# Expert stages: half and quarter tile reloads, one comparison for the first one-hot, transposes inside scatter or gather

## What was changed

- The reloads of slots 0 and 3 in the first step go in quarters (each as soon as TensorE has read it) instead of halves, and wait for the ranks of the experts (`placed_ready`) and no longer for the count of steps (`route_ready`); slots 1, 4, 2 and 5 are reloaded in halves, the first half while the tile is still being read.
- Tiles 6 and 7 (ups) of step 5 and later come in halves, both first halves ahead of both second ones, and the second half of the ups waits for the second halves.
- The first one-hot is made by one comparison over 64 places for each expert, instead of a comparison over 128 places for each choice and an addition.
- The four transposes stand between the two halves of the scatter (in the first step, of the gather), and ScalarE's copy of their result waits for a semaphore of their own.

```diff
             def step(p, ranges, gates, ups, downs, first=False, split=False, halves=None, last=False):
...
+                        if g == 1 and k == 4 and halves is not None:
+                            for s, _ in tiles:
+                                pe.wait_ge(moe_half[l][s], halves * 16)
                         mm = spread_over(ranges, w, 8, g, xe, k, slice(0, 512), k == 0, k == KC - 1)
-                        if first and g == 0 and k == 3:
-                            mm.then_inc(M["four_gates"], 1)
+                        if first and k in ((1, 3, 5), (3,))[g]:
+                            mm.then_inc(M["four_read"], 1)
...
                 if not first:
                     pe.wait_ge(M["y_low"], p + 1)
                     pe.wait_ge(M["oht"], p + 1)
-                    scatter().then_inc(M["pe"], 1)
+                    scatter(range(4))
+                else:
+                    pe.wait_ge(M["onehot"], p + 2)
+                    pe.wait_ge(M["silu"], p + 1)
+                    gather(range(4))
                 pe.wait_ge(M["hidden"], p + 1)
...
                     mm = pe.transpose(psum[:, 2, f * P:(f + 1) * P], hs[:, f * P:(f + 1) * P], const("ident"))
-                mm.then_inc(M["pe"], 1)
-                if not last:
-                    pe.wait_ge(M["onehot"], p + 2)
-                    gather()
+                mm.then_inc(M["hs_turned"], 1)
+                if first:
+                    gather(range(4, KC)).then_inc(M["pe"], 2)
+                else:
+                    scatter(range(4, KC)).then_inc(M["pe"], 2)
+                    if not last:
+                        pe.wait_ge(M["onehot"], p + 2)
+                        gather(range(KC)).then_inc(M["pe"], 1)
                 pe.wait_ge(M["turned"], p + 1)
...
+                    if first and x == 3:
+                        mm.then_inc(M["four_read"], 1)
```

The reloads, in the order of SyncE:

```diff
+            sp.wait_ge(placed_ready, l + 1)
+            a = ranked(3)
+            for x in range(3):
+                sp.wait_ge(moe[l]["four_read"], x + 1)
+                quarter(0, of_expert(a, 0), x, moe_half[l][0])
+                quarter(3, of_expert(a, 1), x, moe_half[l][3])
+            read_by(1, 0)
+            quarter(0, of_expert(a, 0), 3, moe_w[l][0])
+            quarter(3, of_expert(a, 1), 3, moe_w[l][3])
             sp.wait_ge(route_ready, l + 1)
             extra = sp.value_load(pairs_i[0:1, 0:1], min_val=0, max_val=PAIRS - STEPS)
-            a = ranked(3)
-            sp.wait_ge(moe[l]["four_gates"], 1)
-            half(0, of_expert(a, 0), 0, moe_half[l][0])
-            half(3, of_expert(a, 1), 0, moe_half[l][3])
-            read_by(1, 0)
-            half(0, of_expert(a, 0), 1, moe_w[l][0])
             sp.wait_ge(psum_full, uses["slotw", l]["full"])
             load_pieces(l, A["w_expert"][l, 10, :, :], PIECES[2:3])
-            half(3, of_expert(a, 1), 1, moe_w[l][3])
+            sp.wait_ge(moe[l]["four_read"], 4)
+            half(1, A["w_expert"][l, 8, :, :], 0, moe_first[l])
+            half(4, A["w_expert"][l, 11, :, :], 0, moe_first[l])
             read_by(1, 1)
-            load_tile(1, 8)
-            load_tile(4, 11)
+            half(1, A["w_expert"][l, 8, :, :], 1, moe_w[l][1])
+            half(4, A["w_expert"][l, 11, :, :], 1, moe_w[l][4])
+            b = ranked(0)
+            sp.wait_ge(moe[l]["four_read"], 5)
+            half(2, of_expert(a, 2), 0, moe_first[l])
+            half(5, of_expert(b, 0), 0, moe_first[l])
             read_by(1, 2)
-            load_ranked(2, a, 2)
-            b = ranked(0)
-            load_ranked(5, b, 0)
+            half(2, of_expert(a, 2), 1, moe_w[l][2])
+            half(5, of_expert(b, 0), 1, moe_w[l][5])
...
-            load_ranked(6, c, 1)
-            load_ranked(7, d, 1)
+            half(6, of_expert(c, 1), 0, moe_w[l][6])
+            half(7, of_expert(d, 1), 0, moe_w[l][7])
+            half(6, of_expert(c, 1), 1, moe_half[l][6])
+            half(7, of_expert(d, 1), 1, moe_half[l][7])
...
                     sp.wait_ge(moe[l]["pe"], p * 6 + pe_read[w])
-                    if w < 2:
-                        for x in range(2):
-                            load_ranked(((0, 3), (6, 7))[w][x], e[x], w)
+                    if w == 0:
+                        for x, s in enumerate((0, 3)):
+                            load_ranked(s, e[x], 0)
                     else:
                         for y, done in enumerate((moe_w[l], moe_half[l])):
-                            for x, s in enumerate((4, 5)):
-                                half(s, of_expert(e[x], 2), y, done[s])
+                            for x, s in enumerate(((6, 7), (4, 5))[w - 1]):
+                                half(s, of_expert(e[x], w), y, done[s])
```

The first one-hot, on VectorE:

```diff
+            v.tensor_tensor(chosen, m16[:, 0, :, 0:2], m16[:, 1, :, 0:2], ALU.add)
...
-            link(v.tensor_tensor(early_at, m16[:, :, :, 0:2], early.unsqueeze(1).to_broadcast([P, 2, 2, 2]), ALU.mult))
-            link(v.tensor_reduce(early_row.rearrange("p t k -> p k t"), early_at, AX.X, ALU.add))
-            link(v.scalar_tensor_tensor(out=eq4, in0=iota, scalar=1.0, in1=flat(early_row).unsqueeze(2).to_broadcast([P, 4, P]),
-                                        op0=ALU.add, op1=ALU.is_equal))
-            by_k = eq4.rearrange("p (t k) s -> p t k s", t=2)
-            v.tensor_tensor(oh, by_k[:, :, 0, :], by_k[:, :, 1, :], ALU.add).then_inc(M["onehot"], 1)
+            link(v.tensor_tensor(early, early, chosen, ALU.mult))
+            v.scalar_tensor_tensor(out=oh.rearrange("p t (e s) -> p (t e) s", e=2),
+                                   in0=const("iota").rearrange("p (e s) -> p e s", e=2).unsqueeze(1).to_broadcast([P, 2, 2, HALF]),
+                                   scalar=1.0, in1=early.unsqueeze(3).to_broadcast([P, 2, 2, HALF]),
+                                   op0=ALU.add, op1=ALU.is_equal).then_inc(M["onehot"], 1)
```

More of the change, by code:

```diff
@@ L817, in program @@
     early = area(4, 2, 2)
-    early_at = area(8, 2, 2, 2)
-    early_row = area(4, 2, 2)
+    chosen = area(4, 2, 2)
     w128 = area(4, 2, 2)
@@ L925, in program @@
     sel_ready, route_ready, item_ready = sem("sel_ready"), sem("route_ready"), sem("item_ready")
+    placed_ready = sem("placed_ready")
     rows_in, slotw_in = sem("rows_in"), sem("slotw_in")
@@ L928, in program @@
                 ("pe", "onehot", "xe_act", "xe_dve", "oht", "silu", "hidden", "turned", "y_high", "y_low",
-                 "chain", "half", "four_gates", "kept"))
+                 "chain", "half", "four_read", "kept", "hs_turned"))
            for l in range(2)]
     moe_w = [[sem(f"moe{l}_w{s}") for s in range(SLOTS + 4)] for l in range(2)]
-    moe_half = [{s: sem(f"moe{l}_half{s}") for s in (0, 3, 4, 5)} for l in range(2)]
+    moe_half = [{s: sem(f"moe{l}_half{s}") for s in (0, 3, 4, 5, 6, 7)} for l in range(2)]
+    moe_first = [sem(f"moe{l}_first") for l in range(2)]
     out_ready, out_saved = sem("out_ready"), sem("out_saved")
@@ L1086, in half, with quarter @@
                 sp.dma_start(expert_slot(s)[:, cols], src[:, cols]).then_inc(done, 16)
+            def quarter(s, src, x, done):
+                cols = slice(x * TILE // 4, (x + 1) * TILE // 4)
+                sp.dma_start(expert_slot(s)[:, cols], src[:, cols]).then_inc(done, 16)
             def of_expert(e, w):
@@ L1851, in experts, with scatter @@
             keep_tokens(3).then_inc(M["kept"], 1)
-            def scatter():
-                for c in range(KC):
+            def scatter(chunks):
+                for c in chunks:
                     for part in (yel, yeh):
@@ L1868, in last_scatter, with gather @@
                         mm.then_inc(psum_full, 1)
-            def gather(first=False):
-                for c in range(KC):
+            def gather(chunks):
+                for c in chunks:
                     for tt in range(2):
@@ L1875, in gather @@
                                        oh[:, tt, :], start=(tt == 0), stop=(tt == 1))
-                    if first and c == 3:
-                        mm.then_inc(M["half"], 1)
-                mm.then_inc(M["pe"], 5 if first else 1)
+                return mm
             HALVES = ((0, HALF, 0), (HALF, P, 1))
@@ L1894, in experts @@
             pe.wait_ge(M["onehot"], 1)
-            gather(True)
+            gather(range(4)).then_inc(M["half"], 1)
+            gather(range(4, KC)).then_inc(M["pe"], 5)
             def late_routing():
@@ L1909, in late_routing, with step @@
                 mm.then_inc(psum_full, 1)
-            def step(p, ranges, gates, ups, downs, first=False, split=False, downs_split=None, last=False):
+            def step(p, ranges, gates, ups, downs, first=False, split=False, halves=None, last=False):
                 pe.wait_ge(M["xe_act"], p + 1)
@@ L1917, in step @@
                         if split and s in (0, 3):
-                            pe.wait_ge(moe_half[l][s], 16)
+                            pe.wait_ge(moe_half[l][s], 48)
```

(14 more changed lines are left out.)

## The computation

```python
g_val, g_idx = lax.top_k(softmax(t @ w_rg + b_rg), 1)
e_logits = (t @ w_re[g_idx]) + b_re
e_val, e_idx = lax.top_k(e_logits, 2)
e_w = softmax(e_val)                       # combine = g_val * e_w at the two chosen experts
for g in range(4):
    hg = silu(t @ w_gate[g]) * (t @ w_up[g])
    y = y + (hg * combine[:, g]) @ w_down[g]
...
h = h + y
```

## The kernel as it stood

| what | us |
| --- | --- |
| median of 3 runs | 1449.41 |
| the profiled execution: its own time | 1453.34 |
| its span in the trace | 1451.5 |
| TensorE matmuls busy in it | 1374.4 (95%) |
| VectorE busy | 806.7 (56%) |
| ScalarE busy | 570.3 (39%) |
| HBM read, MB | 352.86 |

### One profiled run, no edit

How to read it: one execution, slowest core, us unless ns; L and a number is a source line. 1 busy time by engine, 2 the same in 40 slices (tenths; PEclk the granted TensorE clock), 3 DMA queues, 4 the chain that set the end, 5 groups by cost and what they waited for, 6 DMA issues and landing times.

```text
span 1451.5 us, 25027 instructions
## 1 busy us (share of the span) xinstructions
PE 1374.4 (95%) x9936; PEld 1071.4 (74%) x9936; DVE 806.7 (56%) x1442; ACT 570.3 (39%) x1006; POOL 174.3 (12%) x168
## 2 busy tenths in 40 slices
PE   7999999999999999999999999997989999997896
PEld 6776899999868999999889994443538777453343
DVE  6867777676776766667764855111119466221112
ACT  4566544444565544446434632111116353111111
POOL 2000164232100531313000010000000001000000
PEclk9999999999999999999999999998999999999998
DMA  9141274444314445443541769999997158999993
GB/s 394 54 175 59 82 300 169 183 170 177 117 59 156 175 181 209 190 175 124 226 172 68 300 246 371 393 430 427 426 425 284 60 245 326 396 419 426 426 425 154
DMA packets 30791, 355.41 MB, mean 245 GB/s; under 512 B 3670, under 2 KB 5078, under 8 KB 7904
## 3 DMA queue, kind: packets, MB, share of 16 engines
q1 hardware_dynamic: 29328, 349.34, 59.8%
q0 software_dynamic: 928, 4.30, 0.8%
q10 hardware_dynamic: 432, 0.32, 0.1%
HBM read 352.86 MB, written 1.09 MB: 244 GB/s over the span
## 4 chain that ended last, share of the span: by engine, by line
PE 76%; DMA 12%; DVE 7%; ACT 3%; issue 1%; POOL 1%; SPq 0%; DVEq 0%; ACTq 0%; POOLq 0%
PE psum L1889 14%; PE psum L1327 14%; PE psum L1329 13%; PE psum L1328 13%; DMA arena<-w_expert_dram 8%; DMA ring<-w_expert_dram 3%; PE psum L1874 2%; PE psum L1392 2%; PE psum L1360 2%; DVE weight_low L2603 1%; PE psum L1729 1%; PE psum L1728 1%; PE psum L1730 1%; PE psum L1857 1%; PE psum L1655 1%
## 5 line engine op out<-in xcount | busy, mean ns | idle before, releaser
L1327 PE MATMUL psum<-x_high,weight_low 128*128 128x256 f32 (+1 forms) x1096 | 319.2, 291 | 8.0 <-DVE x_low L2743 2.4
L2603 DVE TENSOR_TENSOR weight_low<-ring,weight_high 128x1024 fp32r<-128x1024 f32 x196 | 251.1, 1292 | 114.3 <-ACT weight_high L2127 113.6
L1328 PE MATMUL psum<-x_low,weight_high 128*128 128x256 f32 (+1 forms) x1096 | 312.5, 285 | 0.0
L1329 PE MATMUL psum<-x_high,weight_high 128*128 128x256 f32 (+1 forms) x1096 | 311.9, 285 | 0.0
L2127 ACT ACTIVATE weight_high<-ring 128x1024 fp32r<-128x1024 f32 x196 | 204.8, 1055 | 146.0 <-PE psum L1329 110.1
L1327 PEld LDWEIGHTS psum<-x_high,weight_low 128*128 128x128 f32 x1096 | 207.1, 189 | 20.4 <-issue 8.4
L1328 PEld LDWEIGHTS psum<-x_low,weight_high 128*128 128x128 f32 x1096 | 207.5, 189 | 0.8 <-issue 0.5
L1329 PEld LDWEIGHTS psum<-x_high,weight_high 128*128 128x128 f32 x1096 | 208.0, 190 | 0.0
L1889 PE MATMUL psum<-ring,xn 128*32 128x512 f32 (+2 forms) x800 | 147.5, 629 | 12.3 <-DMA ring<-w_expert_dram 12.3
L1327 PE MATMUL psum<-hidden_high,weight_low 128*128 128x272 f32 (+1 forms) x512 | 145.9, 285 | 0.1
L1329 PE MATMUL psum<-hidden_high,weight_high 128*128 128x272 f32 (+1 forms) x512 | 145.9, 285 | 0.0
(11 more groups left out here) (412 smaller groups left out, 2488.8 us busy)
## 6 DMA issues: line engine op xcount, KB each, us to landing
ring<-w_dense_dram SPq DMA_DIRECT2D x68, 2048.0 KB, 7.9
ring<-w_expert_dram SPq DMA_DIRECT2D x52, 2048.0 KB, 18.8
ring<-w_expert_dram SPq DMA_DIRECT2D x24, 1024.0 KB, 14.9
ahead_a<-w_expert_dram SPq DMA_DIRECT2D x10, 2048.0 KB, 17.9
arena<-w_expert_dram SPq DMA_DIRECT2D x10, 2048.0 KB, 19.9
constants_sb<-w_expert_dram SPq DMA_DIRECT2D x5, 2048.0 KB, 19.6
in_tokens<-w_expert_dram SPq DMA_DIRECT2D x6, 1280.0 KB, 22.0
arena<-scratch_dram POOLq DMA_DIRECT2D x1, 3328.0 KB, 18.5
```

Source lines behind the costliest of these rows:

```text
L1327: pe.matmul(o, wl[:, c % 4, cols], high, start=start, stop=False)
L1328: pe.matmul(o, wh[:, c % 4, cols], low, start=False, stop=False)
L1329: return pe.matmul(o, wh[:, c % 4, cols], high, start=False, stop=stop)
L2603: v.tensor_tensor(split_view(wl, (name, j), c), quarter_view((name, j), q), split_view(wh, (name, j), c).bitcast(F32), ALU.subtract).then_ ...
```

## On the chip

The edit saved 0.79% of the run time.

The changed kernel takes 1438.89 us (median of 4 runs, 1436.43 to 1440.85) beside 1449.68 us before: 10.8 us less by the medians, and a ratio of 0.9921 with a 95% interval of 0.9904 to 0.9937, that is 9 to 14 us. The traces differ by 13.9 us (spans of 1451.5 and 1437.6 us), as the profiled execution of before, with 1453.34 us, was one of its slower ones (mean granted TensorE clock 0.984, after the change 0.989). Of these 13.9 us, 1.4 lie ahead of the first mixture, where nothing was changed. From the issue of the last whole tile that is loaded ahead to the end of the last scatter, the first mixture takes 223.4 us before and 216.8 after, the second one 224.1 and 217.5.

A forecast was written before the change was run, and what follows sets the result against it. The prediction took the transfer of expert weights to bound both expert stages. Its gains, 4.5 + 2 us for holes and 9 us for the end, summed to 15.5 us, a little less expected: 1435 us, between 1429.5 and 1441.

The forecast's parts named there:

- The bound: In both expert stages: the transfer of expert weights bounds, at about 427 GB/s, 4.9 us per 2.1 MB tile; TensorE waits.
- The holes: Gaps in the weight transfers of both stages: earlier reloads in parts fill most, gaining 4.5 us and 2 us.
- The hole ahead of the reload of tiles 2 and 5: Gap in the transfers before those tiles are reloaded: said to cost 0.6 and 1.3 us in the first stage.
- The one at the first reload: Queue running dry before the first stage's first reload: 27 and 268 GB/s, said to cost 2.8 and 1.1 us.
- The end: Work behind each stage's last landing: split up tiles, hidden copy and no idle spell save 4.5 us a stage, 9 in all.
- the hidden copy: At each stage's end: transposes between the scatter halves hide ScalarE's copy of 0.6 us.
- The first ups no longer begin after an idle spell.: At the stage's end: the first ups, 8.77 us after idling, were compared with 7.07 us for the same sort of pass.
- The way to the other side: Both stages: 21 MB each in halves and quarters at 360 GB/s costs 9 us a stage, near 1453 us; slower: 0.04.

## Afterwards

### Why the prediction was right in direction and too large

The main cause of the measured 10.8 us is twofold, and both halves are about the transfer of expert weights. Reloading the first tiles early and in parts takes holes out of the stream: alone it made the kernel 4.5 us faster (0.9969 of before, 0.9957 to 0.9981). Halving the last up tiles shortens what TensorE does behind the landing that ends the last long wait: alone 7.5 us (0.9948, 0.9934 to 0.9962). With the whole change the ratio is 0.9921 (0.9904 to 0.9937), about the sum. With the one-hot and the transposes put back as they were and the rest changed it was 0.9913 (0.9886 to 0.9941), so these gave nothing that the medians show.

The sizes carry the granted clock of TensorE with them. Six executions of the kernel before with a mean clock of 0.989 or 0.990 took 1445.96 to 1447.11 us, three of the changed kernel at the same clocks 1436.43 to 1439.46: some 8 us at a like clock, an estimate from few executions of separate sets. Whether the change also raises the clock, or chance did, is not shown.

- *The bound.* The prediction said that the stream bounds both mixtures, and that only holes in it and the work behind the last landing count. This held in the main: with the early reloads alone put back the kernel lost 5.5 us by the medians and its stream missed 2.7 us more (384 and 408 GB/s over 47 us, not 400 and 417); with the engines' old orders alone put back the medians lost nothing. Of the 5.5 us only 1 to 2 remain between executions of a like clock, and the executions with the engines' old orders ran at clocks that can hide as much (0.990 to 0.992).
- *The holes: 4.5 us in the first mixture and 2 us in the second.* Over 47 us of each the stream moved 368 and 402 GB/s before, 400 and 417 after; at 427 GB/s that is 3.5 and 1.7 us, 5.2 instead of 6.5. The hole ahead of the reload of tiles 2 and 5 closed as forecast. The one at the first reload did not: SyncE waits 5.3 us for VectorE's ranks, the first quarter goes out 14.5 us behind the last whole tile loaded ahead, and the queue has run dry by then (80 GB/s in the microsecond from 881, 230 in the 3 us from there). And what quarters win in time they seem to lose in rate: 345 GB/s in the 3 us behind with the DMA engines fully busy, where halves in their place move 431; the kernel with halves there took as long (0.9923). The Trainium skill, "DMA: Bandwidth & Descriptors", section "Measured (HBM→SBUF, 128 partitions, SWDGE, issued from GpSimd)", asks for transfers of 1 MiB or more for three quarters of the peak, from measurements of GpSimd's queue. The trace of SyncE's queue agrees in direction: quarters are 512 KB, halves 1 MB.
- *The end: 4.5 us a mixture, 9 in all.* This is the term that was mis-sized most. The prediction let half of the ups run while the second halves land, 3.5 us, and counted 0.6 us for the hidden copy and something for an idle spell that goes away. The first halves do land earlier, but TensorE is then still in the gates, which wait for the whole of slot 3. The chain of waits moved from the last up tile (tile 7) to the last gate tile (slot 3), two tiles or 9.8 us earlier in the stream, with one pass of 7.0 us more behind it: 2.8 us saved a mixture. In the second mixture the traces show the end 16.0 us behind the landing of tile 7, and 19.1 us with the ups put back whole, 3.1 us in all.
- *"The first ups no longer begin after an idle spell."* The spell moved ahead of the gates. In the first mixture of the changed kernel the last gates, behind a wait of 2.5 us, take 8.56 us where the same sort of pass takes 7.07, and the granted clock in that stretch is 0.84, a mean of the full 2.4 GHz and the lower 1.2 GHz:

```profile
1055.71 8.56 PE psum L1903 x64
```

```profile
1055.00:1066.00 11.00, 10.29 (x84) 3.17 (x88) 1.01 (x3) 0.60 (x1) 0.00 (x0) 0.84 1.01 422
```

  In the second mixture the same wait, 1.8 us long there, ended with the clock still full (1.00 in the 11 us from 1399; gates and ups 13.94 us). The Trainium skill, "TensorE: Matmul & The Clock Gate", section "What's actually happening", calls the throttled state the default, which activity releases. The slow pass right behind a wait agrees with that; the second mixture's pass shows that a wait does not always end so.
- *The way to the other side.* The prediction's rival had halves and quarters move at 360 GB/s throughout. The row of 360 GB/s had a DMA share of 0.84, so the engines were partly idle in it: it showed a hole and not a slower rate. In the changed kernel the stretches with halves run at 418 to 422 GB/s, and only the quarters, 4 MB a mixture, were slower in one stretch.

So the direction and both places of the gain were right, but the overlap at the end failed as described, and both terms were sized too large: 5.2 instead of 6.5 us for the holes, 5 to 6 instead of 9 us for the end by the chains, together 10 to 11 us. That this sum meets the 10.8 us so closely is in part luck, as the medians hold a share of the clock.

### What to carry to other kernels

Where a stream of weights is the bound, count what it misses in bytes over a fixed stretch (rate against the undisturbed rate), not in waits of the engine: TensorE was busy for 46.2 of the 47 us in which 6.5 us of transfer were missing. When the last landing is split into halves, the chain moves to the next landing that is still whole; the saving is the distance between the two landings less the work that now stands behind the earlier one (here 9.8 less 7.0 us). Shorter chains on the engines showed no gain in the medians here; in the trace they released the first tile 0.9 us sooner while the queue was empty, worth 1.0 us of transfer. Before differences of a few us are put down to an edit, compare executions with a like granted clock.

### What the runs showed of the hardware

- In a stretch of 3 us behind an empty queue, transfers of 512 KB (quarters, 4 KB a partition) kept the 16 DMA engines as busy as those of 1 MB (0.99 and 1.02) at 345 instead of 431 GB/s. A full share of the DMA engines is thus no proof of the full rate.
- Whether TensorE's clock is lower behind a wait of the same kind differs from one execution to the next and costs 1.5 to 1.7 us a pass (8.56 or 8.77 against 7.07 us). The spread of the unchanged kernel, 1445.96 to 1454.98 us in 22 runs on one chip, goes with the clock: the six with a mean granted clock of 0.989 or 0.990 took 1445.96 to 1447.11 us, the nine with 0.983 to 0.985 took 1451.95 to 1454.98. What sets the clock of an execution was not tested.
